# Angle and decay tables of a chunked state-space scan made by GpSimd instead of VectorE

### What is the reference?

```python
step = jnp.exp(log_step)[:, None]
mag = jnp.exp(lr * step)
ar, ai = mag * jnp.cos(li * step), mag * jnp.sin(li * step)
...
_, _, st_r, st_i = lax.associative_scan(_complex_scan_combine, (a_r, a_i, in_r, in_i), axis=1)
```

### Which lines change?

Five large operations on the two tables and one small memset leave VectorE's program. VectorE signals `chunk_turn` once the chunk's angle and decay per state are ready; GpSimd waits for it, makes both tables in the same order, signals ScalarE (`rot8`) after the angles, and signals `decay_done`, for which VectorE waits ahead of the scan.

```diff
@@ GpSimd, after the zero lags are issued
+            order = Order(pool, pool_order)
+            mag8, turn8 = par[:, 4, :], par[:, 7, :]
+            as3 = [v.rearrange("p (t c) -> p t c", c=NCH) for v in (rot, decay)]
+            pool.wait_ge(cst_in, 16)
+            pool.wait_ge(chunk_turn, 1)
+            order.link(pool.tensor_tensor(as3[0], turn8.unsqueeze(2).broadcast_to([P, ST, NCH]),
+                                          tpos[:, 0:NCH].unsqueeze(1).broadcast_to([P, ST, NCH]), ALU.mult))
+            order.link(pool.tensor_scalar(decay, rot, MAGIC, None, ALU.add))
+            order.link(pool.tensor_scalar(decay, decay, -MAGIC, None, ALU.add))
+            order.link(pool.tensor_tensor(rot, rot, decay, ALU.subtract))
+            pool.sem_inc(rot8, 1)
+            order.link(pool.tensor_copy(as3[1], mag8.unsqueeze(2).broadcast_to([P, ST, NCH])))
+            pool.memset(as3[1][:, :, 0:1], 0.0).then_inc(decay_done, 1)
@@ VectorE, after the three squarings of mag
-            as3 = [v.rearrange("p (t c) -> p t c", c=NCH) for v in (rot, decay)]
-            link(dve.tensor_tensor(as3[0], c8.unsqueeze(2).broadcast_to([P, ST, NCH]),
-                                   tpos[:, 0:NCH].unsqueeze(1).broadcast_to([P, ST, NCH]), ALU.mult))
-            link(dve.tensor_scalar(decay, rot, MAGIC, None, ALU.add))
-            link(dve.tensor_scalar(decay, decay, -MAGIC, None, ALU.add))
-            link(dve.tensor_tensor(rot, rot, decay, ALU.subtract))
-            dve.sem_inc(rot8, 1)
-            link(dve.tensor_copy(as3[1], mag.unsqueeze(2).broadcast_to([P, ST, NCH])))
-            link(dve.memset(as3[1][:, :, 0:1], 0.0))
+            dve.sem_inc(chunk_turn, 1)
@@ VectorE, ahead of the scan
+            dve.wait_ge(decay_done, 1)
```

More of the change, by code:

```diff
@@ L374, in build @@
             sem("cm_done")
+        chunk_turn, decay_done = sem("chunk_turns"), sem("decay_done")
+        pool_order = sem("pool_order")
         rot8, tables = sem("rot8"), sem("tables8")
```

### Where does the old version spend its time?

One profiled execution on the slowest core, in us unless ns is written; L12 is line 12 of the kernel. 1 busy time (PEld: TensorE's weight loads), 2 busy tenths in 40 slices (PEclk: granted clock), 3 DMA queues, 4 the chain that ended last, 5 costly groups with the idle time before them and its releaser, 6 DMA issues.

```text
span 661.2 us, 8103 instructions
## 1 busy us (share of the span) xinstructions
PE 592.0 (90%) x3283; PEld 332.9 (50%) x3283; DVE 221.0 (33%) x544; ACT 121.6 (18%) x289; POOL 71.8 (11%) x87
## 2 busy tenths in 40 slices
PE   3999798999999999999999965999999787888774
PEld 2887246545555554444444644655555444445341
DVE  3649798820022221232202353121221111111117
ACT  2320374001633324100001220011111000001100
POOL 9300000400000000000000001011111111110115
PEclk9999899999999999999999975999999999988987
DMA  9928005892101121121595176799999999999976
GB/s 236 242 82 315 13 21 172 89 178 70 52 24 53 63 64 63 64 74 52 201 423 234 44 288 258 285 414 418 420 419 418 419 419 420 420 419 421 399 251 247
DMA packets 47036, 151.52 MB, mean 229 GB/s; under 512 B 6043, under 2 KB 24011, under 8 KB 34704
## 3 DMA queue, kind: packets, MB, share of 16 engines
q1 hardware_dynamic: 39088, 136.32, 53.6%
q0 software_dynamic: 6272, 11.71, 7.8%
q10 hardware_dynamic: 1632, 2.88, 1.4%
HBM read 142.13 MB, written 16.74 MB: 240 GB/s over the span
## 4 chain that ended last, share of the span: by engine, by line
PE 63%; DMA 17%; DVE 13%; SPq 3%; issue 3%; ACT 1%; DVEq 0%; POOLq 0%; ACTq 0%
PE bank L1478 30%; PE bank L1793 11%; DMA slot<-in_w_expert_gate 9%; PE bank L1715 8%; DMA slot<-in_w_expert_up 5%; PE bank L1819 3%; DVE slot L1070 3%; DMA xr<-in_x 2%; DVE slot L1077 2%; PE bank L1773 1%; SPq L512 1%; PE bank L1646 1%; DVE xr L1441 1%; SPq L516 1%; PE bank L1486 1%
## 5 line engine op out<-in xcount | busy, mean ns | idle before, releaser
L1478 PE MATMUL bank<-hT,ring 128*128 128x512 f32 x256 | 113.1, 597 | 0.0
L1793 PE MATMUL bank<-slot,gates 128*64 128x256 f32 x480 | 81.2, 414 | 3.4 <-DMA slot<-in_w_expert_gate 2.0
L1478 PEld LDWEIGHTS bank<-hT,ring 128*128 128x128 f32 x256 | 47.6, 190 | 57.9 <-issue 57.8
L1793 PEld LDWEIGHTS bank<-slot,gates 128*64 128x64 f32 x480 | 48.1, 149 | 34.2 <-issue 15.3
L662 POOL DMA_INDIRECT xs<-normed_rows,early x16 | 16.2, 1015 | 397.3 <-DVE early L1378 278.6
L1715 PE MATMUL bank<-ring,gates 128*128 128x512 f32 x128 | 55.6, 592 | 0.0
L1413 DVE SCALAR_TENSOR_TENSOR gates<-bank,early,gates 128x256 f32<-128x256 f32 x16 | 7.7, 484 | 142.8 <-ACT gates L903 130.2
L1478 PE MATMUL bank<-ring,hT 128*128 128x256 f32 x192 | 43.9, 391 | 1.5 <-DMA ring<-in_w_in 1.5
L1478 PE MATMUL bank<-slot,ring 128*128 128x512 f32 x96 | 42.8, 593 | 0.0
L1478 PEld LDWEIGHTS bank<-ring,hT 128*128 128x128 f32 x192 | 37.6, 197 | 7.2 <-issue 1.8
L1793 PE MATMUL bank<-ring,gates 128*64 128x256 f32 x160 | 39.9, 407 | 0.0
(11 more groups left out here) (284 smaller groups left out, 704.2 us busy)
## 6 DMA issues: line engine op xcount, KB each, us to landing
slot<-in_w_expert_gate SPq DMA_DIRECT2D x17, 1024.0 KB, 23.1
slot<-in_w_expert_up SPq DMA_DIRECT2D x17, 1024.0 KB, 25.5
slot<-in_w_expert_down SPq DMA_DIRECT2D x17, 1024.0 KB, 29.2
ring<-in_w_in SPq DMA_DIRECT2D x13, 1024.0 KB, 10.4
ring<-in_w_expert_down SPq DMA_DIRECT2D x10, 1024.0 KB, 29.2
free<-in_w_expert_gate SPq DMA_DIRECT2D x5, 1024.0 KB, 29.2
free<-in_w_expert_up SPq DMA_DIRECT2D x5, 1024.0 KB, 29.2
ring<-in_w_expert_gate SPq DMA_DIRECT2D x5, 1024.0 KB, 26.1
```

Source lines behind the costliest of these rows:

```text
L1478: ins = pe.matmul(dst, lhsT, rhs, start=(n == 0), stop=(n == len(pairs) - 1))
L1793: ins = pe.matmul(gu[u % 2][r, up * DE:(up + 1) * DE], xeT[:, u % 2, k, r], w[h][:, up, k, :], start=(k == 0), stop=(k == KD - 1))
```

### How long did it take before?

| what | before |
|---|---|
| median of 3 runs | 661.86 us (660.99 to 664.83) |
| the profiled execution's own time | 663.05 us |
| its span in the profile | 661.2 us |
| TensorE busy | 592.0 us (90%) |
| VectorE busy | 221.0 us (33%) |
| ScalarE busy | 121.6 us (18%) |
| GpSimd busy | 71.8 us (11%) |
| VectorE's share of the chain that ended last | 13% |

### What was predicted before the run?

TensorE was taken to bound the whole kernel, VectorE's chain the changed stretch. 661.9 us less 5.0 taken off VectorE plus 2.5 for overlap with GpSimd gave 659.4 us, 8 times in 10 between 656.0 and 663.0.

### Did it help?

The kernel needs nearly the same time, 0.31% more.

| what | before | after |
|---|---|---|
| median | 661.95 us (660.81 to 664.83, 20 runs) | 664.25 us (662.82 to 665.25, 20 runs) |
| ratio of after to before | | 1.0031, 95% interval 1.0023 to 1.0040 |
| the profiled execution's own time | 663.05 us | 664.21 us |
| its span in the profile | 661.2 us | 662.3 us |
| GpSimd busy | 71.8 us | 83.8 us |

The kernel became slower by 2.3 us. Six operations left VectorE, and its busy time fell by only 0.6 us.

What follows compares the result with a forecast made beforehand.

Steps and rivals of the forecast that it cites:

- VectorE's chain sets the end there: From VectorE's first use of the sines to its copy for TensorE at 107 us, the 4.97 us removed lie on the path.
- GpSimd has time: GpSimd, idle from 21.7 to 115.4 us, runs the six operations in 9 to 12 us, ending near 78 us; no waits.
- The overlap costs 2.5 us: VectorE beside GpSimd's operations: up to 2 us lost at the router-weight product, 0.5 to 1.5 us at root and C products.
- Nothing later gives them back: After TensorE's two stops (4.38 and 1.79 us), the 4.97 us taken off VectorE stay gained through all later stages.
- The other side: VectorE waits about 9 us for all GpSimd operations, less 5 us gained: 666 us; slower by over 0.5% given 0.10.

### Why the prediction missed

The main cause of the measured 664.25 us against 661.95 us is that GpSimd's table operations held VectorE up for 4.57 us, which cancelled the 4.97 us taken off it, and that TensorE, sent ahead and then stopped for 5.00 us, came back at the half clock. The first part is shown by times and traces. The second is shown in the traces of the stage, and the medians do not confirm it by themselves. With GpSimd's operations replaced by two fills of the tables with zeros, the rest unchanged, the time was 658.90 us, 3.0 us below the kernel before. With the tables left on VectorE and the same operations run by GpSimd as well, into buffers that nobody reads, it was 669.77 us, 7.9 us above.

**VectorE's chain sets the end there: right.** The prediction took the 4.97 us of six operations as lying on the path. With GpSimd only filling the tables, VectorE's copy for TensorE did come 4.85 us earlier (101.82 instead of 106.67 us).

**GpSimd has time: right.** The set was put at 9 to 12 us, ending near 78 us. It took 2.22 + 2.78 + 2.77 + 2.36 + 1.03 + 0.13 = 11.3 us and ended at 78.8 us. ScalarE took the angles at 93.9 us and nobody waited for a table. The two one-input operations took longer (2.78 us) than the product of two tensors (2.22 us).

**The overlap costs 2.5 us: the step that failed, by its size.** The prediction added up to 2 us where VectorE hands the tables over, and 0.5 to 1.5 us behind it. The 2 us were about right: 1.71 us, though the mask product was hit and not the router-weight product before it. The 0.5 to 1.5 us at the reciprocal root and the C products were 2.86 us instead: the scaling of the norms took 2.26 us instead of 0.18, because GpSimd's second product of 2.36 us had begun 0.15 us before it, and a product of the root took 0.98 us instead of 0.20 beside GpSimd's copy. The products of C were not reached. The rows at the end of the kernel before had a sign of it already, an addition of VectorE that took 1.80 us when started 0.02 us after one of GpSimd's that took 1.27 us. The prediction read it as a one-off beside a mean of 1.04 us. With 4.6 us in the place of 2.5, the sum would have been 661.9 - 5.0 + 4.6 = 661.5 us, still no loss.

**"Nothing later gives them back": the second step that failed.** The prediction let the 5.0 us gained, and the loss, pass through TensorE unchanged. TensorE's stop of 4.38 us near 70 us shrank to 1.24 + 0.87 us, and its stop near 105 us grew from 1.79 to 5.00 us. The granted clock was 0.58 over the next 28 transposes, against 1.00 before, and VectorE waited 1.6 us for their banks instead of 0.3. That put 2.1 us on the stage. With 40 transposes that nobody reads in the stop the clock stayed at 1.00 and the stage began its gate products at 117.56 us instead of 119.78 us, 1.8 us of which belong to the stop. Without the overlap the term failed too: with the tables only filled, the copy came 4.85 us earlier, TensorE stood 3.07 us, its next 28 transposes took 5.0 us instead of 3.3, and the gate products came 3.4 us earlier and the median 3.0 us. The 661.5 us above and the 1.8 to 2.1 us make 663.3 to 663.6 us against the 664.25 us measured. In a second trace of the changed kernel the stage lost 2.6 us, by which the sum is 664.1 us, so the rest may lie in how late the clock came back; that is not shown.

**The other side, every GpSimd operation waited for in full (about 9 us, 666 us): the mechanism was right, its extent was not.** Three operations of the six were waited for. The two additions lay beside the sums of squares, which have one SBUF input and 0.86 us pauses between them, and ran in 0.81 us as ever. When the tables were moved beside VectorE's long two-input products instead, five of the six cost it something, the loss was 6.1 us and the time 666.00 us.

### What carries over to other kernels?

Before work goes to GpSimd, lay its operations over VectorE's timeline at the new place and count, for each VectorE operation with two SBUF inputs (and for the short one-input scaling met here), the whole rest of the GpSimd product or copy it falls into, not a share of it, and about 0.8 us for one of its additions of a constant. Long operations were not spared: moved beside VectorE's products of 1.36 us, the same set cost 6.1 us instead of 4.57. Not lengthened were sums of one SBUF input beside those additions of a constant (0.81 us), and VectorE's additions that read a PSUM bank beside additions of two tensors (0.69 us). Shortening one of two stops of TensorE may only lengthen the other: add the two before and after, and where the joined stop reaches some microseconds (here 3.07 us and more), look at the granted clock behind it. Transposes that nobody reads, put into that stop, are a good probe of the clock; they brought no clear gain in time (663.86 us with them, 664.25 us without).

### What did the runs show of the hardware?

- An operation of VectorE that is held by one of GpSimd's counts as busy: 1.99 us for a product of 128 x 128 that needs 0.28 us. The busy share hides the wait; the mean length against an undisturbed row shows it.
- A copy with one input, 128 x 1024, took GpSimd 1.03 us, an addition of a constant to 128 x 1024 took it 2.77 us, and the product of two such tensors 2.22 us.
- The two engines take turns: GpSimd's product or copy is waited for to its end, but its addition of a constant, 2.78 us long, held a two-input operation of VectorE for only 0.72 and 0.83 us, and that one ended 0.53 us before it.
- A fill of 128 x 1024 on GpSimd (0.95 and 0.98 us) did not delay VectorE's program, though three small operations beside the first one are recorded up to its end, 1.01, 0.93 and 0.57 us long instead of 0.17, 0.45 and 0.28: the sum behind them started when it would have without. A long record beside GpSimd is therefore a delay only where the next operation starts later.
- Stops of TensorE of 1.79 us left the clock at 1.00; behind stops of 3.07, 4.07, 4.97, 5.00 and 9.21 us the 28 transposes took 5.0, 6.0, 6.1, 5.4 and 5.3 us, from the first start to the last end, instead of 3.3 us. A longer stop did not cost more. The stop of 4.38 us in the kernel before had its price too: the granted clock was 0.93 over the 96 matmuls behind it (22.39 us; 14.02 + 7.15 = 21.17 us in the changed kernel), but TensorE had that time to spare. The Trainium skill, "TensorE: Matmul & The Clock Gate", section "What's actually happening", says that the throttled state is the default and that activity lifts it. The runs agree with the second half: in the changed kernel the clock, 0.58 over the transposes, was 1.00 again over the 7.0 us behind them, with TensorE at work.
- 14 transposes that nobody reads, put into a stop of TensorE that had cost no clock, raised the median by 1.3 us (ratio 1.0019, 1.0008 to 1.0031). Why is open.
